# Turning the roles of the two matmul operands in eight units per layer, so that memory queries and keys leave TensorE already transposed

**Profile.** How to read it: one execution, slowest core, us unless ns; L and a number is a source line. 1 busy time by engine, 2 the same in 40 slices (tenths; PEclk the granted TensorE clock), 3 DMA queues, 4 the chain that set the end, 5 groups by cost and what they waited for, 6 DMA issues and landing times.

```text
span 1706.5 us, 20959 instructions
## 1 busy us (share of the span) xinstructions
PE 1661.8 (97%) x7926; PEld 1376.1 (81%) x7926; DVE 1309.2 (77%) x1346; ACT 1089.9 (64%) x1039; POOL 123.5 (7%) x181
## 2 busy tenths in 40 slices
PE   9999999999999999999999999999999999999996
PEld 7777787888787787788888888888788888888885
DVE  6667555544656665798898898988888988988986
ACT  5557545344436655677777777777677777777774
POOL 0000000000000000011111111111011111111110
PEclk9999999999999999999999999999999999999998
DMA  9731525555553242399999899999899999999993
GB/s 321 258 111 60 201 78 179 191 192 176 195 196 124 74 173 94 121 350 382 370 348 381 325 362 373 370 350 376 304 361 373 356 367 359 342 365 384 351 373 130
DMA packets 150993, 460.64 MB, mean 270 GB/s; under 512 B 10545, under 2 KB 13297, under 8 KB 150897
## 3 DMA queue, kind: packets, MB, share of 16 engines
q1 hardware_dynamic: 104864, 283.63, 46.2%
q0 software_dynamic: 45328, 174.60, 27.9%
q10 hardware_dynamic: 704, 1.08, 0.2%
HBM read 458.24 MB, written 1.05 MB: 269 GB/s over the span
## 4 chain that ended last, share of the span: by engine, by line
PE 90%; DVE 5%; ACT 2%; issue 2%; DMA 0%; DVEq 0%; ACTq 0%
PE ps L1390 27%; PE ps L1392 27%; PE ps L1391 27%; DVE w_lo L785 2%; PE ps L1812 1%; PE ps L1420 1%; ACT w_hi L454 1%; PE ps L1673 1%; PE ps L1651 1%; PE ps L1559 1%; PE ps L1763 1%; PE ps L1764 0%; PE ps L1774 0%; PE ps L1773 0%; PE ps L1572 0%
## 5 line engine op out<-in xcount | busy, mean ns | idle before, releaser
L785 DVE TENSOR_TENSOR w_lo<-raw,w_hi 128x2048 fp32r<-128x2048 f32 x431 | 982.4, 2290 | 217.4 <-ACT w_hi L454 215.9
L454 ACT ACTIVATE w_hi<-raw 128x2048 fp32r<-128x2048 f32 x431 | 826.9, 1920 | 395.4 <-PE ps L1392 386.9
L1390 PE MATMUL ps<-w_hi,x_hi 128*128 128x512 f32 (+1 forms) x1152 | 449.3, 390 | 1.0 <-DVE x_lo L803 0.7
L1392 PE MATMUL ps<-w_hi,x_lo 128*128 128x512 f32 (+1 forms) x1152 | 445.4, 387 | 0.0
L1391 PE MATMUL ps<-w_lo,x_hi 128*128 128x512 f32 (+1 forms) x1152 | 445.2, 386 | 0.0
L1390 PE MATMUL ps<-w_hi,xe_hi 128*128 128x512 f32 x896 | 353.8, 395 | 5.9 <-DVE w_lo L785 3.2
L1392 PE MATMUL ps<-w_hi,xe_lo 128*128 128x512 f32 x896 | 349.5, 390 | 0.0
L1391 PE MATMUL ps<-w_lo,xe_hi 128*128 128x512 f32 x896 | 349.4, 390 | 0.0
L1390 PEld LDWEIGHTS ps<-w_hi,x_hi 128*128 128x128 f32 x1152 | 216.6, 188 | 47.2 <-issue 3.8
L1392 PEld LDWEIGHTS ps<-w_hi,x_lo 128*128 128x128 f32 x1152 | 216.5, 188 | 44.4
L1391 PEld LDWEIGHTS ps<-w_lo,x_hi 128*128 128x128 f32 x1152 | 216.6, 188 | 42.3
(11 more groups left out here) (254 smaller groups left out, 1049.4 us busy)
## 6 DMA issues: line engine op xcount, KB each, us to landing
raw<-w_e SPq DMA_DIRECT2D x171, 1024.0 KB, 7.4
raw<-w_e POOLq DMA_DIRECT2D x165, 1024.0 KB, 7.7
raw<-w_ff SPq DMA_DIRECT2D x33, 1024.0 KB, 5.0
raw<-w_in SPq DMA_DIRECT2D x22, 1024.0 KB, 5.3
raw<-w_mkv SPq DMA_DIRECT2D x16, 1024.0 KB, 5.1
raw<-w_out SPq DMA_DIRECT2D x8, 1024.0 KB, 5.0
raw<-w_mq SPq DMA_DIRECT2D x8, 1024.0 KB, 5.0
raw<-w_mo SPq DMA_DIRECT2D x8, 1024.0 KB, 5.8
```

The lines of the kernel that those rows point to most:

```text
L454: act.activation(w_hi[:, n % SPLIT, :], raw[:, n % RAW, :], ACT.Copy).then_inc(hi_split, 1)
L785: dve.tensor_tensor(w_lo[:, n % SPLIT, :], raw[:, n % RAW, :], w_hi[:, n % SPLIT, :].bitcast(F32), ALU.subtract).then_inc(lo_split, 1)
L1390: pe.matmul(o, xh, wh, start=first, stop=False, **kw)
L1392: return pe.matmul(o, xl, wh, start=False, stop=last, **kw)
```

**Old kernel.**

- time, median of 3: 1703.28 us
- the profiled execution: 1708.29 us, span 1706.5 us
- TensorE busy: 1661.8 us (97%)
- VectorE busy: 1309.2 us (77%)
- ScalarE busy: 1089.9 us (64%)
- chain that ended last: PE 90%, DVE 5%, ACT 2%, issue 2%, DMA 0%
- granted TensorE clock: 0.993 of full speed
- VectorE split of a unit (L785): 2290 ns, x431
- ScalarE rounding of a unit (L454): 1920 ns, x431
- ScalarE copy of a turned group (L602): 1.09 us for two, in the memory stage

**Task.**

```python
def memory_cross_attention(h, mem_n, w_q, w_kv, w_o):
    B, S, _ = h.shape                                   # 1, 256, width 1024
    q = (h @ w_q).reshape(B, S, MEM_HEADS, MEM_HEAD_DIM)   # 4 heads of 256
    k, v = jnp.split(mem_n @ w_kv, 2, axis=-1)
    k = k.reshape(B, N_MEM, MEM_HEADS, MEM_HEAD_DIM)
    v = v.reshape(B, N_MEM, MEM_HEADS, MEM_HEAD_DIM)
    s = jnp.einsum('bqhd,bmhd->bhqm', q, k).astype(jnp.float32) * MEM_SCALE
    p = jax.nn.softmax(s, axis=-1).astype(v.dtype)
    o = jnp.einsum('bhqm,bmhd->bqhd', p, v).reshape(B, S, D_MODEL)
    return o @ w_o

def reference(...):
    ...
    for l in range(DEPTH):                              # DEPTH = 2
        h = h + hybrid_mixer(rmsnorm(h, norm_mix_g[l]), ...)
        h = h + memory_cross_attention(rmsnorm(h, norm_mem_g[l]), rmsnorm(mem, mem_norm_g[l]),
                                       w_mq[l], w_mkv[l], w_mo[l])
        ...
```

**Patch.** Four key units (12 to 15) and four query units (24 to 27) of each layer go through a new `unit_t`: blocks of 128 weight columns are stationary, and 256 tokens move. The result stands turned in PSUM. The 32 transposes of each layer and the eight copies behind them are gone; the keys are copied once to a turned place in `kv`, the queries go from PSUM to `qkt` in two copies by ScalarE (`keep_mq`), and the root of the norm, which can't be applied to a turned query by partition, moves into the scale of the softmax's exponential and into the negated maximum.

```diff
@@ -169,13 +169,15 @@
 
         ge_hi, ge_lo = (x[:, 4:8, :].rearrange("p a (b n) -> p (a b) n", n=P) for x in (x_hi, x_lo))
         mixed = proj[:, :, 0:D]
-        mem_q = proj[:, :, D:2 * D]
         rows = (qkt[0:8, 0, 0:SEQ], qkt[0:8, 0, 0:SEQ], gate[0:8, 0, 0:SEQ])
         gain_rows = hn[0:64, 0, 0:P]
         ang = hn[:, 1, 0:256].rearrange("p (s k t i) -> p s k t i", s=8, k=2, t=TT)
         inv_f = hn[:, 1, 512:512 + ROPE_HALF]
         lam_v = kv[:, 0, D:D + 4 * LAYERS * HD].rearrange("p (v n) -> p v n", v=4)
         pos_f = hn[:, 1, 544:544 + TT]
+
+        def mem_kt(j):
+            return kv[:, j // 4, j % 4 * SEQ:(j % 4 + 1) * SEQ]
 
         def probs(m):
             return proj[:, (m % 4) // 2, C_QF + (m % 2) * SPAN:C_QF + (m % 2 + 1) * SPAN]
@@ -237,7 +239,6 @@
         scored, masked, expd, weighed = sem("scored"), sem("masked"), sem("expd"), sem("weighed")
         p_turned, p_kept, pv_done, pv_taken = sem("p_turned"), sem("p_kept"), sem("pv_done"), sem("pv_taken")
         sub_est = sem("sub_est")
-        mqk_turned, mqk_kept = sem("mqk_turned"), sem("mqk_kept")
         mscored, mmax, mexpd = sem("mscored"), sem("mmax"), sem("mexpd")
         mp_turned, mp_kept, mpv_done, mpv_taken = sem("mp_turned"), sem("mp_kept"), sem("mpv_done"), sem("mpv_taken")
         silu_done, gated, g_turned = sem("silu_done"), sem("gated"), sem("g_turned")
@@ -540,7 +541,8 @@
                 def evict(c):
 
                     act.wait_ge(unit_used, n0 + 2 * c + 2)
-                    act.activation(kv[:, :, (c - 6) * COLS:(c - 5) * COLS], acc(0), ACT.Copy).then_inc(acc_free, 1)
+                    o = kv[:, 1, 0:D].rearrange("p (c n) -> p c n", c=2) if c == 7 else kv[:, :, (c - 6) * COLS:(c - 5) * COLS]
+                    act.activation(o, acc(0), ACT.Copy).then_inc(acc_free, 1)
 
                 def keep_qk(g):
                     act.wait_ge(qk_turned, 8 * l + g + 1)
@@ -595,22 +597,23 @@
                 splits(n0 + 21, n0 + 23)
                 half_turns(6 * l + 3, lambda k: 16 + 8 * l + k, n0 + U_OUT, 1)
                 norm_stats(h, 3 * l + 1, rs_est)
+
+                def keep_mq(c):
+
+                    act.wait_ge(unit_used, n0 + U_MQ + 3 + c)
+                    act.activation(qkt[:, 8 + 4 * c:12 + 4 * c, :], acc(c).rearrange("p c (b n) -> p (c b) n", n=SEQ), ACT.Copy,
+                                   scale=1.0 / math.sqrt(MEM_HD)).then_inc(acc_free, 1)
+
+                keep_mq(0)
                 splits(n0 + 28, n0 + 30)
-
-                def keep_mqk(g):
-                    act.wait_ge(mqk_turned, 8 * l + g + 1)
-                    act.activation(qkt[:, 2 * g:2 * g + 2, :],
-                                   ps[:, 6 + g % 2, :].rearrange("p (b n) -> p b n", b=2), ACT.Copy,
-                                   scale=1.0 / math.sqrt(MEM_HD) if g >= 4 else 1.0).then_inc(mqk_kept, 1)
-
-                for g in range(8):
-                    keep_mqk(g)
+                keep_mq(1)
                 for s in range(MEM_HEADS + 1):
                     if s < MEM_HEADS:
                         act.wait_ge(mmax, MEM_HEADS * l + s + 1)
                         for tt in range(TT):
                             ins = act.activation(mem_p(s)[:, tt, :], ps[:, 4 + s % 2, tt * SEQ:(tt + 1) * SEQ], ACT.Exp,
-                                                 bias=negmax[:, s, tt:tt + 1], accum_out=esum[:, s, tt:tt + 1])
+                                                 bias=negmax[:, s, tt:tt + 1], scale=stat[:, 3 * l + 1, 6 + tt:7 + tt],
+                                                 accum_out=esum[:, s, tt:tt + 1])
                         ins.then_inc(mexpd, 1)
                     if s >= 1:
                         act.wait_ge(mp_turned, MEM_HEADS * l + s)
@@ -967,7 +970,7 @@
 
                 splits(n0 + 15, n0 + 16)
                 dve.wait_ge(unit_used, n0 + 14)
-                dve.tensor_copy(kv[:, :, 0:COLS], acc(0)).then_inc(acc_free, 1)
+                dve.tensor_copy(kv[:, 0, 0:D].rearrange("p (c n) -> p c n", c=2), acc(0)).then_inc(acc_free, 1)
                 splits(n0 + 16, n0 + 17)
 
                 def mask_map(m):
@@ -1082,23 +1085,14 @@
                 half_turns(6 * l + 3, lambda k: 16 + 8 * l + k, n0 + U_OUT, 1)
                 norm(3 * l + 1)
 
-                def evict_q(c):
-
-                    dve.wait_ge(unit_used, n0 + U_MQ + 3 + c)
-                    for tt in range(TT):
-                        ins = dve.tensor_scalar(mem_q[:, tt, c * COLS:(c + 1) * COLS], acc(c)[:, tt, :],
-                                                root(3 * l + 1, tt), None, ALU.mult)
-                    ins.then_inc(acc_free, 1)
-
-                evict_q(0)
                 splits(n0 + 28, n0 + 30)
-                evict_q(1)
                 for s in range(MEM_HEADS + 2):
                     if s < MEM_HEADS:
                         dve.wait_ge(mscored, MEM_HEADS * l + s + 1)
                         link(dve.tensor_reduce(negmax[:, s, :], ps[:, 4 + s % 2, :].rearrange("p (t n) -> p t n", t=TT),
                                                AX.X, ALU.max))
-                        dve.tensor_scalar(negmax[:, s, :], negmax[:, s, :], -1.0, None, ALU.mult).then_inc(mmax, 1)
+                        dve.scalar_tensor_tensor(out=negmax[:, s, :], in0=negmax[:, s, :], scalar=-1.0,
+                                                 in1=stat[:, 3 * l + 1, 6:8], op0=ALU.mult, op1=ALU.mult).then_inc(mmax, 1)
                     if s >= 2:
                         i = s - 2
                         link(dve.reciprocal(einv[:, i, :], esum[:, i, :]))
@@ -1438,6 +1432,20 @@
                                   wh[:, k, :], wl[:, k, :], kt == 0, kt == KT - 1)
                 ins.then_inc(unit_used, 1)
 
+            def unit_t(n, half, pair, tn=None):
+
+                pe.wait_ge(lo_split, n + 1)
+                wh, wl = slot4(w_hi, n, SPLIT), slot4(w_lo, n, SPLIT)
+                for k in range(4):
+                    kt = 4 * half + k
+                    if tn is not None:
+                        pe.wait_ge(lo_turned, KT * tn + kt + 1)
+                    for j in range(4):
+                        o, part = acc(pair)[:, j // 2, j % 2 * SEQ:(j % 2 + 1) * SEQ], slice(j * P, (j + 1) * P)
+                        ins = mm3(o, wh[:, k, part], wl[:, k, part], x_hi[:, kt, :], x_lo[:, kt, :],
+                                  kt == 0 and j % 2 == 0, kt == KT - 1, skip_group_check=True)
+                ins.then_inc(unit_used, 1)
+
             def narrow_part(which, bank, a, b):
 
                 tn = (0, 6, 11)[which]
@@ -1509,8 +1517,8 @@
                 pe.wait_ge(fl_neg, l + 1)
                 turn(6 * l + 1, (1, 2, 3))
                 pe.wait_ge(acc_free, a0 + 4)
-                unit(n0 + 12, 0, 0, tn=6 * l + 1)
-                unit(n0 + 13, 1, 0, tn=6 * l + 1)
+                unit_t(n0 + 12, 0, 0, tn=6 * l + 1)
+                unit_t(n0 + 13, 1, 0, tn=6 * l + 1)
 
                 def turn_qk(g):
 
@@ -1528,7 +1536,7 @@
                 for g in range(4):
                     turn_qk(g)
                 pe.wait_ge(acc_free, a0 + 7)
-                unit(n0 + 14, 0, 0)
+                unit_t(n0 + 14, 0, 0)
                 pe.wait_ge(logf_ready, l + 1)
                 pe.wait_ge(pool_made, 5)
                 pe.wait_ge(acc_free, a0 + 6)
@@ -1595,7 +1603,7 @@
                         u = 15 + KV_STEPS.index(s)
                         if u % 2 == 0:
                             pe.wait_ge(acc_free, a0 + u // 2)
-                        unit(n0 + u, u % 2, 0)
+                        (unit_t if u == 15 else unit)(n0 + u, u % 2, 0)
                     if s == 0:
                         for f in range(CK_FIRST, N_FOX):
                             turn_ck(f)
@@ -1611,16 +1619,17 @@
                     unit(b + 2, 0, 1)
                     turn(tn, (0, 1))
                     unit(b + 3, 1, 1)
+                    to_q = unit_t if tn % 6 == 3 else unit
                     if after:
-                        unit(b + 4, 0, 0, tn=tn)
+                        to_q(b + 4, 0, 0, tn=tn)
                     else:
                         narrow_part(2, ROUTE_BANK, 0, 4)
                         keep_warm(4, 0)
                     turn(tn, (2, 3))
                     if after:
-                        unit(b + 5, 0, 1)
-                        unit(b + 6, 1, 0, tn=tn)
-                        unit(b + 7, 1, 1)
+                        to_q(b + 5, 0, 1)
+                        to_q(b + 6, 1, 0, tn=tn)
+                        to_q(b + 7, 1, 1)
                     else:
                         keep_warm(14, 0)
 
@@ -1629,27 +1638,16 @@
                 half_turns(6 * l + 3, n0 + U_OUT)
 
 
-                for g in range(8):
-                    if g >= 2:
-                        pe.wait_ge(mqk_kept, 8 * l + g - 1)
-                    if g == 4:
-                        pe.wait_ge(acc_free, a0 + 14)
-                    src = kv if g < 4 else mem_q
```

(11 more changed lines are left out.)

**Forecast.** The prediction took TensorE to bound the kernel (busy 97% of the span). Its terms, 5.1 us added plus 0.4 us taken back minus 11.6 us saved, gave -6.1 us, so 1697.1 us, 8 in 10 between 1694.5 and 1699.6.

**Effect.** About level: a run takes 0.29% less time than it did.

The changed kernel took 1700.63 us (median of 15 runs, 1697.8 to 1703.97). The kernel before, timed beside it and counted with its first three runs, took 1705.51 us (median of 15, 1702.71 to 1708.62), 2.2 us more than the three runs alone. The ratio is 0.9971, with a 95% interval of 0.9964 to 0.9979: faster by 4.9 us, 3.6 to 6.1 us. The sign is right, the measured time is outside the range.

A forecast was written before the change was run, and what follows sets the result against it.

The forecast's parts named there:

- The cost of a turned unit: Key and query units: 48 matmuls of 256 columns replace 24 of 512, 0.32 us more each, 5.1 us for sixteen.
- The rival of exposed weight loads: In the turned units, unhidden 188 ns loads set the pace: 9.0 us a unit, kernel near 1749 us; chance of slower 0.04.
- The saving: Between last query unit and first memory score, transposes and waits for copies go: 5.8 us a layer, 11.6 us in all.
- The 0.4 us taken back for VectorE's late splits: At the first memory scores, VectorE's second split may delay the first maximum by some 0.2 us in each layer.
- the base: Time of the kernel before, 1703.28 us from three runs, from which 6.1 us was subtracted to forecast 1697.1 us.
- the later stages should only move earlier: Stages after the memory scores, experts included, are TensorE's too and should only move earlier; no size given.

**Why the prediction was right in its two terms and wrong in its time.**

**The main cause of the measured gain.** Making queries and keys turned from the start removes 32 transposes and eight copies per layer that stood alone on TensorE's path, and charges 0.3 us to each of the sixteen units. Each side was measured alone. With only the transposes and copies left out, the kernel was 10.9 us faster (ratio 0.9936, 0.9917 to 0.9954), and the first memory score came 5.82 us earlier. With only the units cut into 256-column matmuls it was 6.3 us slower (1.0037, 1.0023 to 1.0051), and three units cost 0.9 to 1.0 us in its trace. The two add up to -4.6 us, which their intervals leave open by about 4 us either way; the change itself measured -4.9 us. The finer check is in the traces: two executions with the same stretch at half clock ahead of the experts, one of the kernel before and one of the changed kernel, begin the experts at 705.7 and 699.6 us, 6.1 us apart.

**The cost of a turned unit: right.** The forecast took 5.76 us for 48 matmuls of 256 columns from the dense tail, against 5.44 us for 24 of 512, hence 0.32 us for a unit and 5.1 us in all. The changed kernel has 5.76 us between starts 48 matmuls apart. The exchange of roles itself costs nothing: roles kept or exchanged, the pace is 120 ns.

**The rival of exposed weight loads: did not come.** It would have given 9.0 us for a unit and 1749 us. The weights' loads last 192 ns as a row and still pass at one each 120 ns.

**The saving: right.** 5.8 us per layer were forecast from the distance between the last query unit and the first score. The trace without the transposes shows 5.82 us.

**The 0.4 us taken back for VectorE's late splits: near in size, wrong in reason.** The first maximum came 1.93 us after the first score, not later than before (2.04 us). What was given back is in the softmax, as far as the traces show: the exponential now takes the norm's root as a scale per partition and lasts 560 ns instead of 470 ns, and TensorE's first wait for it grows from 0.31 to 0.49 us. No run has this change alone. The gain of layer 0 falls from 3.34 us at the first score to 3.1 us at the dense part, so some 0.5 us in two layers. That the size was near is luck.

**The step that failed: the base, three runs of 1703.28 us taken as fixed.** The sum subtracted its 6.1 us from the median of three runs that lay 1.75 us apart. (1703.28 - 6.1 is 1697.2; the forecast wrote 1697.1.) With twelve more runs the kernel before is at 1705.51 us. That is 2.2 us of the 3.5 us by which the measured 1700.63 us lies above the forecast; from 1705.51 us the same sum gives 1699.4 us, still 1.2 us below the measured time. The range allowed nothing for the spread between executions: 6 us in those fifteen runs, 1702.0 to 1710.8 us in the 35 of the two later comparisons. The traces name two sources of it. One is a stall at the loop over the experts, told below. The other is stretches at half clock: the one from 592 us on came in one of the changed kernel's executions and not in the other, and cost 2.5 us. The Trainium skill's page "TensorE: Matmul & The Clock Gate", Part 1, has in its table a half rate of 1.2 GHz and a full rate of 2.4 GHz. The windows agree where they lie within such a stretch (0.50) or outside one (1.00).

**The other 1.3 us: "the later stages should only move earlier" was not met in the profiled pair.** TensorE loops over the expert pairs, and at a turn of that loop it sometimes stands still for 2.1 to 2.25 us, followed by some 3.4 us at half clock (starts 0.43 us apart instead of 0.23 us). In the profiled executions the kernel before had one such stall and 741.0 us between its first and last gather (the matmuls that pick an expert's tokens); the changed kernel had two and 745.3 us, so 4.3 of the 8.6 us that it was ahead at the first gather were gone at the last. In another execution of the changed kernel there was none, and 738.0 us. A stall with its slow clock is worth some 3.4 us ((745.3 - 738.5) / 2, with 738.5 us when the loop is written out). With TensorE's loop written out the kernel before took 1703.15 us and the changed one 1696.34 us beside it: 6.8 us apart, where the kernels with loops are 4.9 us apart (3.6 to 6.1 us) and in a second comparison 5.1 us by the ratio (3.2 to 6.8 us) and 6.4 us by the medians. The forecast gain of 6.1 us lies at the edge of the first interval and inside the second, so this shortfall is itself barely clear of the spread. The loop may account for it, but that is not shown. Writing it out brought 2.2 us to the kernel before (0.9 to 3.8 us); to the changed kernel it brought 4.3 us across two comparisons and 2.1 us within one, and intervals as wide as these leave room for no difference at all. One execution with two stalls and one with none say nothing of how often the changed kernel stalls.

The granted clock, recorded for each execution, bears on it too. Among executions with the same mean clock of 0.993, 0.994 and 0.995 the kernel before took 1707.1, 1706.0 and 1704.7 us on average (26 runs) and the changed one 1701.6, 1700.8 and 1698.1 us (25 runs): 5.4, 5.2 and 6.7 us apart. (The runs of the kernel before are those of the two later comparisons, the changed kernel's those of the first and the third.) Over all 35 and 27 such executions the mean clock was 0.9945 and 0.9939, and 0.001 of it goes with 1.4 to 1.8 us. By these figures an estimated 0.8 to 1.0 us of the shortfall goes with a lower granted clock. Stalls at the loop bring such stretches with them, but whether the change brings them about or chance did stays open.

The Trainium skill's page "Runtime: NRT & Kernel Launch", section "Instruction fetch mechanics", says that a taken branch whose target isn't in the engine's current window of instructions forces a fetch before execution goes on. The place of the stalls, and their absence with the loop written out, agree with it. No run here shows the fetch itself, nor why the same turn takes 2.1 us in one execution and 0.7 us in another.

**What to carry to other kernels.**

If a matmul's result is only transposed afterwards, exchange stationary and moving operand: the price is the difference in pace of the two shapes, to be read from starts at the same shape elsewhere in the trace (here 5.76 against 5.44 us for a unit), and the gain is the exposed stretch of transposes and copies (here 5.8 us a layer, all of it). Before a gain of some microseconds is subtracted from a median, take enough runs to fix that median (three were 2.2 us off here), and look at what differs between executions of the same kernel: a stall at a loop's turn cost 3.4 us and a stretch at half clock 2.5 us, and two single profiles can differ by more than the change. Read the gain stage by stage, at landmarks that both traces have, between executions whose clock fell at the same places.

**What the runs showed of the hardware that was not expected.**

- At the turn of TensorE's loop over the experts, a stall of 2.11, 2.17 and 2.25 us without a releaser, in 0, 1 or 2 of its two turns in an execution; the other seven turns in five profiles with the loop took 0.23 to 0.69 us, and three profiles with the loop written out have no such idle time there.
- Stationary loads listed at 192 ns pass at one each 120 ns beside 256-column matmuls, whichever operand is the stationary one.
- A `fp32r` matmul of 256 columns costs 120 ns from start to start at full clock and one of 512 columns 227 ns: halving the columns costs 6% in pace, not more.
- ScalarE's exponential of 128 x 256 values from PSUM took 470 ns with scale 1 and 560 ns with a scale per partition.
- The clock fell to half at the same two places in most of the eight profiles: at the end of layer 1's attention (from between 587 and 599 us) in six, and within 2 us of the experts' first gather in seven. The stretch in the attention cost 2.5 us between two executions of the changed kernel.
